# A layer norm's last steps with separate products for values and squares, a one-instruction variance, and centring and scaling moved to VectorE

## The chip, the cores and the metric

The kernel runs on the 8 cores of one Trainium2 chip. Each core has TensorE (matmuls, results to PSUM), VectorE, ScalarE, GpSimd and SyncE (SP, which here issues most transfers); they run side by side and wait for each other by semaphores. In the profile's rows they are called PE, DVE, ACT, POOL and SP. The cores don't exchange data. The metric is the device time of the slowest core in microseconds (us).

## The reference

One step of a one-layer encoder for 1024 prompt positions and 64 sample positions, model width 2048: a projection of the modulated input, two groups of attention heads, an output projection, and a post-norm. The change is in the post-norm alone:

```python
def _layer_norm(x, g, b):
    xf = x.astype(jnp.float32)
    mu = jnp.mean(xf, axis=-1, keepdims=True)
    var = jnp.mean(jnp.square(xf - mu), axis=-1, keepdims=True)
    return ((xf - mu) * lax.rsqrt(var + LN_EPS)).astype(x.dtype) * g + b

def _layer_out(x, oa, ga, ob, gb, gate, w_out, ln_g, ln_b):
    mixed = jnp.concatenate([oa * jax.nn.silu(ga), ob * jax.nn.silu(gb)], axis=-1)
    y = jnp.einsum('btm,md->btd', mixed, w_out)
    return _layer_norm(ALPHA * x + gate[:, None, :] * y, ln_g, ln_b)
```

All numbers are 32-bit floats.

## The kernel before

Each core has its own 136 positions (8 of the sample, 128 of the prompt: ROWS) and computes the whole output for them. The output stands transposed: 16 tiles (KT), each with 128 of the 2048 channels on the partitions and the 136 positions as columns. So the mean over channels is a sum over partitions and tiles, and the norm's gain and offset (lng, lnb) are one number per partition.

The order on each engine is written out by hand, one block of code per engine, with explicit semaphores. An instruction with a wait holds up all that stands behind it on its engine. No scheduler moves anything.

The end of the kernel runs like this. TensorE computes the 16 tiles of the output projection one after the other (L1119, 16 matmuls each, two passes per matmul). VectorE takes each from PSUM in two instructions (L915, for the sample's 8 columns and the prompt's 128, whose gates differ), with `y = psum * gate + alpha_x`, where alpha_x is ALPHA times the input, scaled long before. To keep the sums small, a mean over the first 8 tiles (mean0, L927) is taken off every tile: from the first eight by GpSimd in one instruction (L669), from each of the last eight by VectorE (L929). ScalarE squares each tile into the columns beside it (L600), so that a tile's slice `y[:, j, :]` holds 136 values and 136 squares. GpSimd adds these slices of 272 columns up (y_sum, L674), all but the last one.

Then the sums over partitions: a matmul with a matrix of ones adds y_sum (L1277) and, into the same bank, the last tile's slice (L1279, which waits for the last Square). VectorE makes mean and E[y^2] + EPS out of it (L940, L941), mean^2 (L943) and the variance (L944). ScalarE takes the root (L602), VectorE the reciprocal (L946, rstd).

The 16 tiles are finished in four parts of four (Y_PARTS, 0 to 3), each in three steps: centre (L364, minus mean, one instruction for a part), scale (L372, times rstd, one instruction for a part) and affine (gain and offset per partition, one instruction per tile; L608 on ScalarE, L378 elsewhere). VectorE centres parts 0 and 2 and scales 0, 1 and 2; GpSimd centres 3 and 1 and scales 3; the affine is ScalarE's for 0 and 1, VectorE's for 2 and GpSimd's for 3. SP stores the parts in the order 0, 3, 2, 1 (L435), 272 KB each, and waits for all of them.

## Time and profile before

| | |
|---|---|
| time, median of 2 runs (lowest, highest) | 507.32 us (506.89, 507.74) |
| the profiled execution's own time | 506.54 us |
| its span on the slowest core, core 1 (all cores) | 504.7 us (499.6 to 504.7) |
| busy on core 1: TensorE | 441.6 us (87%) |
| VectorE | 292.3 us (58%) |
| ScalarE | 139.8 us (28%) |
| GpSimd | 116.2 us (23%) |
| the last output-projection matmul ends (core 1) | 488.31 us |
| the last affine ends | 499.90 us |

The span runs from the first to the last instruction of a core; the execution's own time has the launch and the end around it. Busy shares are means over the whole span. The part that the change touches is the last 16 us, and there the rows of single engines in order of time say more than any share: when an instruction starts, how long it takes, and what its engine waited for.

### The profile page before, as it was taken

The page shows a single profiled execution, that of the slowest core. Times are in us where ns is not written, and L with a number is a line of the kernel's source. Part 1 is how long each engine was busy: PE and PEld are TensorE (multiplying, and loading weights), DVE is VectorE, ACT ScalarE, POOL GpSimd, SP SyncE. Part 2 cuts the span into 40 slices and gives each one's busy share as a digit, 9 for nine tenths or more (in the row PEclk, how much of TensorE's full clock was granted, in tenths as well). Part 3 has the DMA queues.
Part 4 walks back from the last instruction along what each step waited for, and adds up shares of the span by engine and source line. Part 5 has one row for each costly group of instructions (what it writes and reads, how often), then busy time and mean ns, then how long its engine had stood idle before and what let it go on. Part 6 is the DMA issues. An engine that isn't in the chain of part 4 may idle for free.

```text
span 504.7 us, 10056 instructions; the slowest of 8 cores (499.6 to 504.7 us)
## 1 busy us (share of the span) xinstructions
PE 441.6 (87%) x4237; PEld 368.3 (73%) x4237; DVE 292.3 (58%) x565; ACT 139.8 (28%) x273; POOL 116.2 (23%) x105
## 2 busy tenths in 40 slices
PE   5529889989998896999999998899699999999970
PEld 1228687877896794589999997896454548999970
DVE  3154574754845751799999999966323533212225
ACT  1033141240340402522212311215534464100122
POOL 0053152350541512000011100310312122002716
PEclk9999898997999998999999999999959999999995
DMA  7999999999999985265999988698328999399302
GB/s 184 324 326 332 322 331 323 339 337 325 338 328 328 336 297 140 83 205 217 303 290 325 276 266 266 188 271 206 98 22 267 294 328 329 149 330 364 132 0 88
DMA packets 25180, 128.78 MB, mean 255 GB/s; under 512 B 2992, under 2 KB 10112, under 8 KB 10672
## 3 DMA queue, kind: packets, MB, share of 16 engines
q1 hardware_dynamic: 19616, 122.15, 72.4%
q10 hardware_dynamic: 5520, 6.00, 7.4%
q8 instruction: 33, 0.54, 0.4%
q14 instruction: 11, 0.09, 0.1%
HBM read 126.48 MB, written 1.66 MB: 254 GB/s over the span
## 4 chain that ended last, share of the span: by engine, by line
PE 50%; DVE 26%; DMA 13%; issue 4%; ACT 2%; POOL 2%; ACTq 1%; SPq 1%; POOLq 0%; DVEq 0%
DMA rows_plain<-in_x_t 13%; PE psum L1119 12%; DVE kept L874 9%; DVE rows_plain L876 9%; PE psum L1109 6%; PE psum L982 4%; PE psum L1009 4%; PE psum L1213 3%; PE psum L1010 3%; PE psum L1011 3%; PE psum L1187 3%; PE psum L1127 3%; PE psum L1160 3%; DVE rows_rounded L719 2%; DVE rows_rounded L717 2%
## 5 line engine op out<-in xcount | busy, mean ns | idle before, releaser
L1109 PEld LDWEIGHTS psum<-kept 128*128 128x128 f32 x1024 | 121.6, 191 | 7.9 <-issue 6.9
L1109 PE MATMUL psum<-kept 128*128 128x136 f32 x1024 | 126.0, 282 | 0.0
L1009 PE MATMUL psum<-weights_rounded,rows_rounded 128*128 128x320 f32 (+3 forms) x224 | 73.8, 329 | 18.5 <-DVE rows_rounded L719 6.6
L659 POOL TENSOR_SCALAR weights_plain<-weights_plain,kept 128x256 f32<-128x256 f32 (+3 forms) x34 | 26.5, 786 | 190.6 <-DVE kept L844 131.1
L1010 PE MATMUL psum<-weights_rounded,rows_rounded 128*128 128x320 f32 (+3 forms) x224 | 69.3, 309 | 0.0
L1011 PE MATMUL psum<-weights_rounded,rows_rounded 128*128 128x320 f32 (+3 forms) x224 | 69.1, 308 | 0.0
L732 DVE TENSOR_TENSOR kept<-kept,psum 128x320 f32<-128x320 f32 (+3 forms) x98 | 42.8, 458 | 44.7 <-PE psum L1011 44.6
L1009 PEld LDWEIGHTS psum<-weights_rounded,rows_rounded 128*128 128x128 f32 (+1 forms) x224 | 42.2, 188 | 27.2 <-issue 10.8
L619 POOL TENSOR_TENSOR weights_rounded<-kept,weights_rounded 128x1096 fp32r<-128x1096 f32 x16 | 41.9, 2640 | 87.5 <-ACT weights_rounded L456 87.5
L1119 PE MATMUL psum<-scoring_plain,kept 128*128 128x136 f32 x512 | 60.5, 279 | 0.0
L1119 PEld LDWEIGHTS psum<-scoring_plain,kept 128*128 128x128 f32 x512 | 59.7, 190 | 0.3 <-issue 0.3
L874 DVE MAX8 kept<-rows_plain 128x8 f32<-128x1024 f32 (+1 forms) x50 | 52.9, 1058 | 1.4
L876 DVE MATCH_REPLACE8 rows_plain<-kept,rows_plain 128x1024 f32<-128x1024 f32 (+1 forms) x50 | 52.0, 1041 | 0.0
L982 PE MATMUL psum<-kept 128*2 128x128 f32 x1024 | 39.2, 307 | 4.1 <-DMA kept<-in_w_ada_first 4.0
L1010 PEld LDWEIGHTS psum<-weights_rounded,rows_rounded 128*128 128x128 f32 (+1 forms) x224 | 42.5, 190 | 0.2
L1011 PEld LDWEIGHTS psum<-weights_rounded,rows_rounded 128*128 128x128 f32 (+1 forms) x224 | 42.4, 189 | 0.2
L456 ACT ACTIVATE weights_rounded<-kept 128x1096 fp32r<-128x1096 f32 x16 | 17.1, 1114 | 91.0 <-DMA kept<-in_w_first 91.0
L559 ACT ACTIVATE weights_plain<-psum 128x512 f32<-128x512 f32 x42 | 23.5, 597 | 51.5 <-PE psum L1187 44.2
L465 ACT ACTIVATE rows_plain<-rows_plain,kept 128x896 f32<-128x896 f32 (+2 forms) x48 | 29.0, 683 | 31.2 <-DMA rows_plain<-in_x_t 25.9
L982 PEld LDWEIGHTS psum<-kept 128*2 128x2 f32 x1024 | 26.5, 93 | 14.9 <-DMA kept<-in_w_ada_first 5.5
L548 ACT ACTIVATE weights_plain<-weights_plain,kept 128x257 f32<-128x257 f32 (+3 forms) x34 | 27.5, 814 | 34.8 <-DVE kept L818 34.2
L915 DVE SCALAR_TENSOR_TENSOR rows_plain<-psum,kept,scoring_plain 128x8 f32<-128x8 f32 (+1 forms) x32 | 7.7, 284 | 36.3 <-PE psum L1119 36.3
(172 smaller groups left out, 447.2 us busy)
## 6 DMA issues: line engine op xcount, KB each, us to landing
kept<-in_w_tiles SPq DMA_DIRECT2D x48, 1024.0 KB, 9.7
kept<-in_w_ada_first SPq DMA_DIRECT2D x32, 1024.0 KB, 15.9
kept<-in_w_ada_gate SPq DMA_DIRECT2D x16, 1024.0 KB, 9.4
rows_plain<-in_x_t SPq DMA_DIRECT2D x8, 1096.0 KB, 23.3
kept<-in_w_first SPq DMA_DIRECT2D x8, 1096.0 KB, 20.7
weights_plain<-bias_lines ACTq DMA_DIRECT2D x16, 256.0 KB, 6.4
scoring_plain<-in_x_rows ACTq DMA_DIRECT2D x1, 1088.0 KB, 10.8
out_y_t<-rows_plain SPq DMA_DIRECT2D x4, 272.0 KB, 2.9
```

The source lines that it names most:

```text
L465: ins = act.activation(x[:, i, a:b], x[:, i, a:b], ACT.Identity, bias=m[:, i, w:w + 1], scale=m[:, PK + i, w:w + 1])
L548: ins = act.activation(v, v, ACT.Exp, scale=-1.0, bias=stat[:, i, w:w + 1], accum_out=stat[:, i, 2 + w:3 + w])
L619: pool.tensor_tensor(w_lo[v % SS], raw, w_hi[v % SS].bitcast(F32), ALU.subtract).then_inc(lo_ready, 1)
L732: dve.tensor_tensor(dst, dst, src, ALU.add).then_inc(kv_read, 1)
L874: dve.max(top, sc).then_inc(step, 1)
L876: dve.match_replace(sc, top, sc, TAKEN).then_inc(step, 1)
L982: ins = pe.matmul(bank(6 + p % 2)[32 * j:32 * j + 2, 0:P], c_t[:, 2 * k:2 * k + 2], w[:, P * j:P * j + P], start=(k == 0), stop=(k == KT - ...
L1009: pe.matmul(Z, hi, w_hi[f][:, c:c + n], start=(i == 0), stop=False)
L1010: pe.matmul(Z, hi, w_lo[f][:, c:c + n], start=False, stop=False)
L1011: ins = pe.matmul(Z, lo, w_hi[f][:, c:c + n], start=False, stop=(i == PK - 1))
L1109: ins = pe.matmul(bank(t % 2)[:, 0:ROWS], w[:, P * k:P * k + P], h_rows[:, k, :], start=(k == 0), stop=(k == KT - 1))
L1119: ins = pe.matmul(out_psum(t)[:, 0:ROWS], w[:, P * k:P * k + P], mixed[:, k, :], start=(k == 0), stop=(k == KT - 1))
```

## The change

The last tile first. Its early mean is taken off alpha_x beforehand by GpSimd (last_less), so VectorE makes it in its final form, and Square waits for that directly (y_made). The product with ones is cut in two, values into bank 6 and squares into bank 7, each of y_sum first and then of the last tile; the last values' product waits only for the tile (y_made), the squares' for Square. VectorE starts with the mean when the values' product is done (y_total); the variance is one instruction, E[y^2] from PSUM times 1/D minus mean^2. EPS is no longer added there but given to the root as its bias, a column that VectorE sets (eps_set).

Then the parts. GpSimd centres part 3 and does nothing else. VectorE scales 3, then centres and scales 0, 1 and 2, and does the affine of 2. ScalarE does the affine of 3, 0 and 1, and then issues the store of part 2 itself; SP stores 3, 0 and 1.

```diff
@@ -297,6 +297,7 @@
     ends_loaded = count("ends_loaded")
     x_scaled, y_made, y_less, y_squared, y_summed = (count(n) for n in ("x_scaled", "y_made", "y_less", "y_squared", "y_summed"))
     early_summed, early_mean, early_read, early_less = (count(n) for n in ("early_summed", "early_mean", "early_read", "early_less"))
+    last_less, y_total, eps_set = count("last_less"), count("y_total"), count("eps_set")
     sums_done, mean_ready, ln_chain, var_ready, std_ready, rstd_ready = \
         (count(n) for n in ("sums_done", "mean_ready", "ln_chain", "var_ready", "std_ready", "rstd_ready"))
     y_centred, y_scaled = ([count(f"{n}{i}") for i in range(len(Y_PARTS))] for n in ("y_centred", "y_scaled"))
@@ -377,6 +378,13 @@
         for j in range(*Y_PARTS[n]):
             ins = engine.tensor_scalar(y[:, j, 0:ROWS], y[:, j, 0:ROWS], lng[:, j:j + 1], lnb[:, j:j + 1], ALU.mult, ALU.add)
         ins.then_inc(y_ready[n], 1)
+
+
+    def store_y(engine, n):
+
+        a, b = Y_PARTS[n]
+        engine.wait_ge(y_ready[n], 1)
+        engine.dma_start(outs["y_t"][:, ROWS * a:ROWS * b].rearrange("p (k n) -> p k n", n=ROWS), y[:, a:b, 0:ROWS]).then_inc(y_stored, 16)
 
 
     @block.sync
@@ -428,11 +436,8 @@
                     sp.dma_start(dst, io[name]).then_inc(more_loaded, 16)
             if kind == "tile" and i < NT and i % 4 == 0:
                 load_sample_tabs(range(i // 2, i // 2 + 2))
-        for n in (0, 3, 2, 1):
-
-            a, b = Y_PARTS[n]
-            sp.wait_ge(y_ready[n], 1)
-            sp.dma_start(outs["y_t"][:, ROWS * a:ROWS * b].rearrange("p (k n) -> p k n", n=ROWS), y[:, a:b, 0:ROWS]).then_inc(y_stored, 16)
+        for n in (3, 0, 1):
+            store_y(sp, n)
         sp.wait_ge(y_stored, 16 * len(Y_PARTS))
         sp.wait_ge(kv_stored, 64)
 
@@ -596,17 +601,22 @@
         act.wait_ge(early_less, 1)
         act.activation(y[:, 0:KT_EARLY, ROWS:], y[:, 0:KT_EARLY, 0:ROWS], ACT.Square).then_inc(y_squared, 1)
         for j in range(KT_EARLY, KT):
-            act.wait_ge(y_less, j + 1 - KT_EARLY)
+            if j == KT - 1:
+                act.wait_ge(y_made, KT)
+            else:
+                act.wait_ge(y_less, j + 1 - KT_EARLY)
             act.activation(y[:, j, ROWS:], y[:, j, 0:ROWS], ACT.Square).then_inc(y_squared, 1)
         act.wait_ge(var_ready, 1)
-        act.activation(rstd, var, ACT.Sqrt).then_inc(std_ready, 1)
-
-        for n in (0, 1):
+        act.wait_ge(eps_set, 1)
+        act.activation(rstd, var, ACT.Sqrt, bias=top8[:, 0:1]).then_inc(std_ready, 1)
+
+        for n in (3, 0, 1):
             a, b = Y_PARTS[n]
             act.wait_ge(y_scaled[n], 1)
             for j in range(a, b):
                 ins = act.activation(y[:, j, 0:ROWS], y[:, j, 0:ROWS], ACT.Identity, bias=lnb[:, j:j + 1], scale=lng[:, j:j + 1])
             ins.then_inc(y_ready[n], 1)
+        store_y(act, 2)
 
 
     @block.gpsimd
@@ -667,6 +677,8 @@
         pool.wait_ge(early_read, 1)
         rows = y[:, 0:KT_EARLY, 0:ROWS]
         pool.tensor_tensor(rows, rows, mean0.unsqueeze(1).broadcast_to([P, KT_EARLY, ROWS]), ALU.subtract).then_inc(early_less, 1)
+        pool.wait_ge(x_scaled, 1)
+        pool.tensor_tensor(alpha_x[:, KT - 1, :], alpha_x[:, KT - 1, :], mean0, ALU.subtract).then_inc(last_less, 1)
         for j in range(KT - 1):
             pool.wait_ge(y_squared, max(1, j + 2 - KT_EARLY))
             if j:
@@ -675,10 +687,7 @@
             else:
                 pool.wait_ge(early_less, 1)
                 pool.tensor_copy(y_sum, y[:, 0, :]).then_inc(y_summed, 1)
-        for n in (3, 1):
-            centre(pool, n)
-        scale(pool, 3)
-        affine(pool, 3)
+        centre(pool, 3)
 
 
     @block.vector
@@ -911,9 +920,13 @@
         for j in range(KT):
             B = out_psum(j)
             dve.wait_ge(tile_done, NT + j + 1)
+            if j == KT - 1:
+                dve.wait_ge(last_less, 1)
             for r, w in ((slice(0, OWN_S), 1), (slice(OWN_S, ROWS), 0)):
                 ins = dve.scalar_tensor_tensor(y[:, j, r], B[:, r], gate_cols[:, j, w:w + 1], alpha_x[:, j, r], ALU.mult, ALU.add)
             ins.then_inc(y_made, 1)
+            if j == KT - 1:
+                break
             dve.wait_ge(y_made, j + 1)
             if j < KT_EARLY:
                 if j == 0:
@@ -928,27 +941,20 @@
                     dve.wait_ge(early_read, 1)
                 dve.tensor_tensor(y[:, j, 0:ROWS], y[:, j, 0:ROWS], mean0, ALU.subtract).then_inc(y_less, 1)
 
-        chained = [0]
-
-        def linked(ins):
-
-            ins.then_inc(ln_chain, 1)
-            chained[0] += 1
-            dve.wait_ge(ln_chain, chained[0])
-
+        dve.memset(top8[:, 0:1], EPS).then_inc(eps_set, 1)
+        dve.wait_ge(y_total, 1)
+        dve.tensor_scalar(mean, bank(6)[:, 0:ROWS], 1.0 / D, None, ALU.mult).then_inc(mean_ready, 1)
+        dve.wait_ge(mean_ready, 1)
+        dve.tensor_tensor(spare, mean, mean, ALU.mult).then_inc(ln_chain, 1)
+        dve.wait_ge(ln_chain, 1)
         dve.wait_ge(sums_done, 1)
-        dve.tensor_scalar(mean, bank(6)[:, 0:ROWS], 1.0 / D, None, ALU.mult).then_inc(mean_ready, 1)
-        linked(dve.tensor_scalar(var, bank(6)[:, ROWS:2 * ROWS], 1.0 / D, EPS, ALU.mult, ALU.add))
-        dve.wait_ge(mean_ready, 1)
-        linked(dve.tensor_tensor(spare, mean, mean, ALU.mult))
-        dve.tensor_tensor(var, var, spare, ALU.subtract).then_inc(var_ready, 1)
+        dve.scalar_tensor_tensor(var, bank(7)[:, 0:ROWS], 1.0 / D, spare, ALU.mult, ALU.subtract).then_inc(var_ready, 1)
         dve.wait_ge(std_ready, 1)
         dve.reciprocal(rstd, rstd).then_inc(rstd_ready, 1)
-        centre(dve, 0)
-        for n in (0, 1):
+        scale(dve, 3)
+        for n in (0, 1, 2):
+            centre(dve, n)
             scale(dve, n)
-        centre(dve, 2)
-        scale(dve, 2)
         affine(dve, 2)
 
 
@@ -1274,9 +1280,13 @@
                 pe.wait_ge(ends_loaded, 16 * 2)
                 pe.matmul(bank(1)[:, 0:ROWS], ones, y_early, start=True, stop=True).then_inc(early_mean, 1)
         pe.wait_ge(y_summed, KT - 1)
-        pe.matmul(bank(6)[:, 0:2 * ROWS], ones, y_sum, start=True, stop=False)
+        pe.wait_ge(gate_copied, 1)
+        pe.matmul(bank(6)[:, 0:ROWS], ones, y_sum[:, 0:ROWS], start=True, stop=False)
+        pe.matmul(bank(7)[:, 0:ROWS], ones, y_sum[:, ROWS:], start=True, stop=False)
+        pe.wait_ge(y_made, KT)
+        pe.matmul(bank(6)[:, 0:ROWS], ones, y[:, KT - 1, 0:ROWS], start=False, stop=True).then_inc(y_total, 1)
         pe.wait_ge(y_squared, 1 + KT - KT_EARLY)
-        pe.matmul(bank(6)[:, 0:2 * ROWS], ones, y[:, KT - 1, :], start=False, stop=True).then_inc(sums_done, 1)
+        pe.matmul(bank(7)[:, 0:ROWS], ones, y[:, KT - 1, ROWS:], start=False, stop=True).then_inc(sums_done, 1)
 
 
 # ---- launch: the eight cores' inputs laid out, and their results joined ----
```

On VectorE the end of the program, from behind the last tile's L915 (L926 in the changed kernel) on, reads like this before; rows_plain holds y, the sums and the moments, kept the constants, and 128x4x136 is a part of four tiles:

```order
L929 TENSOR_TENSOR rows_plain<-rows_plain 128x136 [waits y_made]
L940 TENSOR_SCALAR rows_plain<-psum 128x136 [waits sums_done]
L941 TENSOR_SCALAR rows_plain<-psum 128x136
L943 TENSOR_TENSOR rows_plain<-rows_plain 128x136 [waits mean_ready,ln_chain]
L944 TENSOR_TENSOR rows_plain<-rows_plain 128x136 [waits ln_chain]
L946 RECIPROCAL rows_plain<-rows_plain 128x136 [waits std_ready]
L364 TENSOR_TENSOR rows_plain<-rows_plain 128x4x136 [waits var_ready,mean_ready]
L372 TENSOR_TENSOR rows_plain<-rows_plain 128x4x136 [waits y_centred0,rstd_ready]
L372 TENSOR_TENSOR rows_plain<-rows_plain 128x4x136 [waits y_centred1,rstd_ready]
L364 TENSOR_TENSOR rows_plain<-rows_plain 128x4x136 [waits var_ready,mean_ready]
L372 TENSOR_TENSOR rows_plain<-rows_plain 128x4x136 [waits y_centred2,rstd_ready]
```

and like this in the changed kernel (L365 centres, L373 scales):

```order
L944 MEMSET kept 128x1
L946 TENSOR_SCALAR rows_plain<-psum 128x136 [waits y_total]
L948 TENSOR_TENSOR rows_plain<-rows_plain 128x136 [waits mean_ready]
L951 SCALAR_TENSOR_TENSOR rows_plain<-psum,rows_plain 128x136 [waits sums_done,ln_chain]
L953 RECIPROCAL rows_plain<-rows_plain 128x136 [waits std_ready]
L373 TENSOR_TENSOR rows_plain<-rows_plain 128x4x136 [waits y_centred3,rstd_ready]
L365 TENSOR_TENSOR rows_plain<-rows_plain 128x4x136 [waits var_ready,mean_ready]
L373 TENSOR_TENSOR rows_plain<-rows_plain 128x4x136 [waits y_centred0,rstd_ready]
L365 TENSOR_TENSOR rows_plain<-rows_plain 128x4x136 [waits var_ready,mean_ready]
L373 TENSOR_TENSOR rows_plain<-rows_plain 128x4x136 [waits y_centred1,rstd_ready]
L365 TENSOR_TENSOR rows_plain<-rows_plain 128x4x136 [waits var_ready,mean_ready]
L373 TENSOR_TENSOR rows_plain<-rows_plain 128x4x136 [waits y_centred2,rstd_ready]
```

Two small operations have left the front, and one centring and one scaling have come in behind the reciprocal; the four instructions of the affine of part 2 end both lists.

On ScalarE the same place, from the last Square on, in the changed kernel; L611 is the root with the table load that it needs, L617 the affine, L387 the store of part 2:

```order
L608 ACTIVATE rows_plain<-rows_plain 128x136 [waits y_made]
L611 ACT_TABLE_LOAD [waits eps_set]
L611 ACTIVATE rows_plain<-rows_plain,kept 128x136 [waits var_ready]
L617 ACTIVATE rows_plain<-rows_plain,kept 128x136 [waits y_scaled3]
L617 ACTIVATE rows_plain<-rows_plain,kept 128x136 x3
L617 ACTIVATE rows_plain<-rows_plain,kept 128x136 [waits y_scaled0]
L617 ACTIVATE rows_plain<-rows_plain,kept 128x136 x3
L617 ACTIVATE rows_plain<-rows_plain,kept 128x136 [waits y_scaled1]
L617 ACTIVATE rows_plain<-rows_plain,kept 128x136 x3
L387 DMA out_y_t<-rows_plain 128x4x136 [waits y_ready2]
```

Of the root's two waits the one for epsilon stands on the table load and the one for the variance on the root itself; before, the load had no wait. Part 3's affine and a store have been added.

## Rows read from the trace of the kernel before

**Rows 1.** Spans and granted clock of all cores, the slowest core's row

```profile
core 1: 504.7 us, clock 0.958
```

**Rows 2.** Chain that ended last, from 455 on: start us, us, what

```profile
462.35 25.96 PE psum L1119 x224
...
497.97 1.93 POOL rows_plain L378 x3
```

**Rows 3.** Timeline of VectorE: start us, us, engine line op out<-in xcount [idle before <-releaser]

```profile
488.33 0.48 DVE L915 SCALAR_TENSOR_TENSOR rows_plain<-psum,kept,scoring_plain 128x8 f32<-128x8 f32 x2 [2.89 <-PE psum L1119]
488.85 0.30 DVE L929 TENSOR_TENSOR rows_plain<-rows_plain 128x136 f32<-128x136 f32 x1
490.32 0.30 DVE L940 TENSOR_SCALAR rows_plain<-psum 128x136 f32<-128x136 f32 x1 [1.17 <-PE psum L1279]
...
491.88 1.00 DVE L946 RECIPROCAL rows_plain<-rows_plain 128x136 f32<-128x136 f32 x1 [0.38 <-ACT rows_plain L602]
492.80 0.75 DVE L364 TENSOR_TENSOR rows_plain<-rows_plain 128x544 f32<-128x544 f32 x1
493.65 3.43 DVE L372 TENSOR_TENSOR rows_plain<-rows_plain 128x544 f32<-128x544 f32 x2
497.01 0.71 DVE L364 TENSOR_TENSOR rows_plain<-rows_plain 128x544 f32<-128x544 f32 x1
497.83 0.73 DVE L372 TENSOR_TENSOR rows_plain<-rows_plain 128x544 f32<-128x544 f32 x1
498.59 1.15 DVE L378 TENSOR_SCALAR rows_plain<-rows_plain,kept 128x136 f32<-128x136 f32 x4
```

**Rows 4.** Timeline of ScalarE at the end, its last affine cut at four instructions

```profile
489.19 0.32 ACT L600 ACTIVATE rows_plain<-rows_plain 128x136 f32<-128x136 f32 x1 [3.39 <-DVE rows_plain L929]
489.52 1.28 ACT L602 ACT_TABLE_LOAD   x1
491.53 0.32 ACT L602 ACTIVATE rows_plain<-rows_plain 128x136 f32<-128x136 f32 x1 [0.72 <-DVE rows_plain L944]
...
495.35 1.68 ACT L608 ACTIVATE rows_plain<-rows_plain,kept 128x136 f32<-128x136 f32 x4 [3.51 <-DVE rows_plain L372]
```

**Rows 5.** Timeline of GpSimd, and of line L674 all durations (min/median/max)

```profile
466.87 0.41 POOL L677 COPY rows_plain<-rows_plain 128x272 f32<-128x272 f32 x1 [1.21 <-ACT rows_plain L597]
...
L674 POOL TENSOR_TENSOR rows_plain<-rows_plain x14: 757/759/762, 467.4 to 485.9; 128x272 f32<-128x272 f32 x14
...
491.64 1.33 POOL L364 TENSOR_TENSOR rows_plain<-rows_plain 128x544 f32<-128x544 f32 x1 [5.01 <-DVE rows_plain L944]
494.70 1.80 POOL L372 TENSOR_TENSOR rows_plain<-rows_plain 128x544 f32<-128x544 f32 x1
```

**Rows 6.** The stores: last three issues in the timeline; line L435, issue ns, landing

```profile
499.93 1.53 SPq L435 DMA_DIRECT2D out_y_t<-rows_plain  x3
...
L435 SPq DMA_DIRECT2D out_y_t<-rows_plain x4: 390/452/547, 497.1 to 500.9; - x4
...
DMA to landing us min/median/max: 2.5/2.9/3.4
```

**Rows 7.** TensorE: the last product in the timeline; lines L1277 and L1275, ns

```profile
489.56 0.72 PE L1279 MATMUL psum<-rows_plain,weights_plain 128*128 128x272 f32 x2 [0.80 <-ACT rows_plain L600]
...
L1277 PE MATMUL psum<-rows_plain,weights_plain x2: 392/392/393, 488.1 to 488.4; 128*128 128x272 f32 x2
...
L1275 PE MATMUL psum<-rows_plain,weights_plain x2: 279/279/279, 462.0 to 462.1; 128*128 128x136 f32 x2
```

**Rows 8.** Timeline of ScalarE, an earlier table load and the function behind it

```profile
276.44 1.28 ACT L539 ACT_TABLE_LOAD   x1
277.74 1.11 ACT L539 ACTIVATE rows_plain<-rows_plain 128x1088 f32<-128x1088 f32 x1
```

**Rows 9.** The page's DMA issues by line: count, KB each, median us to landing

```profile
weights_plain<-bias_lines ACTq DMA_DIRECT2D x16, 256.0 KB, 6.4
```

**Rows 10.** Line L484, an output stored from ScalarE's queue at 189.5

```profile
DMA to landing us min/median/max: 2.5/2.5/2.5
```

## The prediction

> **What bounds the kernel now.** I read the spans of the cores first. Core 1 is the slowest at 504.7 us [rows 1], and its profiled execution took 506.54 us, 1.84 us more than the span. The two timed runs have a median of 507.32 us, 0.78 us above that execution; I make the sum in the trace and carry its difference to the median.
>
> Then the chain of work that ended last. Up to 488.31 it is an unbroken run of output-projection matmuls on TensorE, and at its far end stands GpSimd's affine (L378), ending at 499.90 [rows 2]. The change touches nothing ahead of the last tile that this chain runs through, so everything is decided in the 16.4 us between 488.31 and 504.7. I read these engine by engine in the timeline.
>
> VectorE [rows 3]: the last tile is taken from PSUM (L915, to 488.81), centred by the early mean (L929), and then VectorE waits 1.17 us for the sums. L940 to L944 make mean and variance from 490.32 on. The reciprocal starts at 491.88. After it, look at the multiplications by 1/std (L372): the first two take 3.43 us together, the third 0.73 us, though all three have one shape. During the first two GpSimd ran two-input operations on the same kind of tiles; during the third it ran its affine, which has one tensor input. So two engines hold each other up there. ScalarE [rows 4]: the last Square, a table load of 1.28 us, Sqrt at 491.53, and an affine that begins only at 495.35, since it waits for the first multiplication. GpSimd [rows 5]: 1.33 us for its first centring, and 1.80 us for its multiplication from 494.70, beside VectorE's long ones. Stores [rows 6]: one had left earlier, three go out back to back from 499.93 on, and the span ends 4.77 us after that.
>
> **The change, part by part.** All times are on core 1's clock.
>
> *The last tile.* GpSimd takes the early mean from the last slice of alpha_x beforehand, so L929 (0.30 us with a gap on each side) leaves the path: Square starts at 488.85 instead of 489.19 and ends at 489.17. The added GpSimd operation on 136 columns lies behind its large subtraction, where GpSimd then sits idle for 1.21 us before L677; an addition on 272 columns took 0.76 us [rows 5], twice the work, so this costs nothing. Without that cover it would delay the sums' chain by at most 0.76 us, which has slack too, for TensorE reaches L1277 long after.
>
> *Two products instead of one.* Before, one product of 272 columns (two passes) waited for Square and took 0.72 us from 489.56. A pass of 272 columns is shown with 392 ns and one of 136 with 279 ns [rows 7], so a 136-column product takes about 0.72 - 2 x 0.113 = 0.49 us. The values' product no longer waits for Square: 0.05 us after L915 it runs from 488.86 to 489.35. The squares' product starts at 489.22 and ends at 489.71. The two added passes for y_sum stand where TensorE waits anyway.
>
> *Mean and variance.* VectorE starts 0.04 us after the product: mean 489.39 to 489.69 (0.30, as L940), its square 489.72 to 490.02, and the variance in one instruction, 490.05 to 490.35. For this last one no row has the shape; the bounds are 0.30 (L940) and 0.48 (both pieces of L915), and I take 0.30, since one instruction on 136 columns does what L915 does in two on 8 and on 128. The squares' product is done 0.3 us ahead, so it waits for nobody. The memset of epsilon lies in the wait for the values' product.
>
> *Sqrt.* It could start at 490.38, but its table load starts at 489.18, right behind Square, and takes 1.28 us: Sqrt starts at 490.48. In the new order the load itself carries the wait for epsilon, set just behind L915, and not the one for the variance; were it the latter, 1.28 us would be added. Bias is now a column of SBUF: between 0.32 us (Sqrt before) and 0.42 us (one of L608's four in 1.68 us, with scale and bias as columns) I take 0.40. The reciprocal then starts at 490.91, 0.97 us earlier than before.
>
> *Centring part 3.* GpSimd starts 0.11 us after ScalarE could see the variance (491.53 to 491.64 before), at 490.49, and with 1.33 us is done at 491.82. The reciprocal's result is there at 491.91. So VectorE's first multiplication starts at 491.94 with both just present. If GpSimd were slower by more than 0.1 us, it would set the end.
>
> *Centring and scaling by VectorE alone.* GpSimd is now idle, so I take the undisturbed rows: 0.83 us from the start of a centring to that of its multiplication (0.82 and 0.85 shown), and 0.66 us from a multiplication to the next centring (0.73 less the 0.07 by which L364 at 497.01 starts before the one ahead of it ends). From 491.94: three times (0.66 + 0.83) to the last multiplication at 496.41, 0.76 more to the affine at 497.17, and 1.15 us for it: VectorE ends at 498.32. Before, GpSimd ended at 499.90. So VectorE does more work and still ends 1.6 us sooner: 0.97 from the earlier reciprocal, the rest because nothing waits for GpSimd.
>
> *Affine by ScalarE.* Its three groups of 1.68 us start when the multiplications of parts 3, 0 and 1 are done: 492.71, and then one behind the other, so they end at 494.39, 496.07 and 497.75. That is before VectorE's end; if each of the twelve instructions were 0.05 us slower, ScalarE would be the last.
>
> *Stores.* Parts 3 and 0 leave early. SP issues part 1 at 497.78, ScalarE part 2 at 498.35. Before, three transfers were left behind the last affine; now one, with another half under way. Bounds: 4.77 us from the last ready part to the span's end, as with three, and 2.9 us (the shortest landing, 2.5, and 0.4 for the end: the last store was issued at 500.9, landed at most 3.4 later, and the span ended at 504.7). I take the median landing of 2.9 plus 0.4: 501.65. That the second queue belongs to ScalarE brings nothing by itself: SP's issue of about 0.45 us would be over by then.
>
> *Sum.* 504.7 - 501.65 = 3.05, about 3.1 us: 1.0 to the reciprocal, 0.6 in the normalisation, 1.5 in the stores. 506.54 - 3.1 = 503.4 by the profiled execution; by the median of the runs 507.32 - 3.1 = 504.2. With the unknown terms at their bad ends (stores 1.5 worse, variance 0.18 longer, Sqrt 0.02) the gain is 1.4 us, at their good ends 3.5.
>
> **A rule against it.** ScalarE's earlier loads show what a switch of tables costs: a load at 276.44 of 1.28 us, and the function that needed it starts at 277.74, 1.30 us after the load's start [rows 8]. This price is in the sum. The Trainium skill (ScalarE: Activation LUTs, "What ACT_TABLE_LOAD costs") puts a whole switch at about 2.66 us, a load and a drain of 1.38 us. By that Sqrt would not start before 491.84, an estimate from that page, and the gain would shrink by 1.36 us; the row at 277.74 disagrees.
>
> **The rivals.**
> (a) The table switch becomes the wait. Before, Sqrt started 2.01 us after its load's start, hidden behind the variance; whether it could have started sooner this stage doesn't show. If it needs all 2.01, it starts at 491.19, and everything behind is 0.71 us later: 504.9. For it: nothing covers the load's end any more. Against: the 1.30 us at 277.74. By the Trainium skill's 2.66 us for a switch (the same page and section) the time would be 505.6, an estimate; at 277.74 the trace disagrees.
> (b) Mean and variance get no shorter (the two products hold each other up, or the variance waits for the squares). The reciprocal stays at 491.88, and 0.97 us are lost: 505.2. Against: 0.3 us of slack at the squares' product.
> (c) Slower than before: the long multiplications are not GpSimd's doing but come with ScalarE working beside VectorE on the same tiles. Then all four take 1.72 us (3.43 / 2), 0.99 more each, 3.96 in all: 508.2. It decides from 0.78 us more each on, where the gain is gone. Against: centring and multiplication at 497.01 and 497.83 took 0.71 and 0.73 with ScalarE's affine on.
> (d) ScalarE's store lands late: its transfers of 256 KB landed after 6.4 us in the median [rows 9]. 498.35 + 6.4 + 0.4 = 505.15, or 507.8: no gain. Against: those ran beside the weights' stream and in small pieces; an output of ScalarE's queue (L484) landed in 2.5 us [rows 10].
>
> **How the numbers follow.** The forecast has 0.70, (a) 0.10, (b) 0.09, (c) 0.03, (d) 0.04, and 0.04 is for what I don't see. The predicted time is 504.2. Its own gain of 1.4 to 3.5 us gives 503.8 to 505.9, and the runs' own level, 506.54 to 507.74 so far, adds about 0.8 below. (a) and (b) lie inside, (c) and (d) don't. The range is 502.9 to 506.0. Two per cent, about what a measurement of this kernel can tell from no change, is 10.1 us; no case comes near it, since the whole stretch from the last product at 489.56 to the end is 15.1 us: faster 0.01, same 0.98, slower 0.01.
>
> **What would show it.** Right: Square within 0.1 us of L915's end; 1.5 us from there to the variance's end; Sqrt directly behind its load; every multiplication near 0.73 us; parts 3 and 0 stored before VectorE ends; the end about 3.3 us after VectorE's last affine. Wrong: a multiplication beyond 1 us, a gap between the load's end and Sqrt, GpSimd's centring ending after the reciprocal, or a landing above 4 us for ScalarE's store.

## The result, and the profile after

The changed kernel takes 504.62 us in the median, the kernel before 507.92 in the same comparison: a ratio of 0.993 with a 95% interval of 0.9908 to 0.9952. So it is faster by 0.5 to 0.9%, which is no difference by a bar of 2%. Forecast were 504.2 us in a range of 502.9 to 506.0.

The spans of single cores scatter by more than that (498.0 to 503.2 us in the profiled execution), since each reaches the last tile at another time. What the change touches is seen more sharply in the *stretch* of a core, from the start of VectorE's first instruction on the last tile (L915, L926 in the changed kernel) to the end of the span. Up to the last affine the engines agree on all eight cores within 0.03 us; only the landing of the stores scatters. All figures of this table come from the traces and are medians of the eight cores in us, counted from that instruction. Spans are read to 0.1 us, so the last two columns hold to about 0.05. The experiments below are entered too.

| kernel | reciprocal starts | last affine ends | from there to the span's end | stretch |
|---|---|---|---|---|
| before | 3.54 | 11.56 | 5.11 | 16.67 |
| changed | 2.59 | 9.91 | 3.42 | 13.33 |
| front_only | 2.59 | 10.51 | 5.12 | 15.63 |
| end_only | 3.54 | 11.02 | 3.40 | 14.43 |
| load_waits | 3.86 | 11.18 | 3.16 | 14.34 |
| early_root | 2.52 | 9.91 | 3.47 | 13.38 |
| pool_two | 2.59 | 14.16 | 2.94 | 17.10 |
| pool_one | 2.59 | 13.54 | 3.30 | 16.84 |
| dve_all | 2.79 | 10.11 | 3.29 | 13.41 |
| sp_stores | 2.59 | 9.91 | 3.15 | 13.07 |
| halves | 2.59 | 9.91 | 2.74 | 12.65 |
| halves_timed | 2.59 | 9.91 | 2.77 | 12.68 |
| halves_moved | 2.59 | 9.66 | 3.23 | 12.90 |
| changed_again | 2.59 | 9.92 | 3.29 | 13.21 |

The times of pool_two, pool_one, early_root and the first run of halves are not compared, because many executions beside them ran at a lower granted clock; their stretches are. Of load_waits, sp_stores and dve_all, which have one timed execution each, only the trace is read.

The timeline of the changed kernel on its slowest core, core 2, answers to [rows 3], [rows 4], [rows 5] and [rows 7]; start us, us, engine, line, operation, then the idle time before and what ended it:

```profile
489.91 0.48 DVE L926 SCALAR_TENSOR_TENSOR rows_plain<-psum,kept,scoring_plain 128x8 f32<-128x8 f32 x2 [2.89 <-PE psum L1125]
...
490.43 0.32 ACT L608 ACTIVATE rows_plain<-rows_plain 128x136 f32<-128x136 f32 x1 [3.06 <-DVE rows_plain L926]
...
490.45 0.50 PE L1287 MATMUL psum<-rows_plain,weights_plain 128*128 128x136 f32 x2
490.76 1.28 ACT L611 ACT_TABLE_LOAD   x1
...
490.80 0.50 PE L1289 MATMUL psum<-rows_plain,weights_plain 128*128 128x136 f32 x2
490.98 0.30 DVE L946 TENSOR_SCALAR rows_plain<-psum 128x136 f32<-128x136 f32 x1 [0.58 <-PE psum L1287]
491.32 0.30 DVE L948 TENSOR_TENSOR rows_plain<-rows_plain 128x136 f32<-128x136 f32 x1
491.65 0.30 DVE L951 SCALAR_TENSOR_TENSOR rows_plain<-psum,rows_plain 128x136 f32<-128x136 f32 x1
492.06 0.41 ACT L611 ACTIVATE rows_plain<-rows_plain,kept 128x136 f32<-128x136 f32 x1
492.10 1.33 POOL L365 TENSOR_TENSOR rows_plain<-rows_plain 128x544 f32<-128x544 f32 x1 [3.89 <-DVE rows_plain L951]
492.50 1.00 DVE L953 RECIPROCAL rows_plain<-rows_plain 128x136 f32<-128x136 f32 x1 [0.54 <-ACT rows_plain L611]
493.53 0.73 DVE L373 TENSOR_TENSOR rows_plain<-rows_plain 128x544 f32<-128x544 f32 x1
494.18 0.72 DVE L365 TENSOR_TENSOR rows_plain<-rows_plain 128x544 f32<-128x544 f32 x1
494.30 4.81 ACT L617 ACTIVATE rows_plain<-rows_plain,kept 128x136 f32<-128x136 f32 x12 [1.83 <-DVE rows_plain L373]
495.00 0.73 DVE L373 TENSOR_TENSOR rows_plain<-rows_plain 128x544 f32<-128x544 f32 x1
...
498.70 1.13 DVE L379 TENSOR_SCALAR rows_plain<-rows_plain,kept 128x136 f32<-128x136 f32 x4
499.86 0.38 ACTq L387 DMA_DIRECT2D out_y_t<-rows_plain  x1
```

The two products run almost side by side, VectorE waits 0.58 us for the sums instead of 1.17, the variance is there at 491.95, and the root starts at 492.06, 0.02 us behind its load. From 493.53 to 499.83 VectorE waits for no other engine; three times it stands still for about 0.1 us behind a centring of its own. Its four multiplications, the line's view, against [rows 3], where two took 3.43 us together:

```profile
L373 DVE TENSOR_TENSOR rows_plain<-rows_plain x4: 727/727/727, 493.5 to 497.9; 128x544 f32<-128x544 f32 x4
```

In the chain of work that ended last, the end now reads, where [rows 2] ended in GpSimd's affine:

```profile
490.76 1.28 ACT L611
492.04 0.01 issue
492.06 0.42 ACT rows_plain L611
492.47 0.02 issue
492.50 1.01 DVE rows_plain L953
...
499.31 0.52 DVE rows_plain L379 x2
```

GpSimd is not in it any more, but ScalarE's table load is. The stores, against [rows 6], from the line's view (issue, landing):

```profile
L387 SPq DMA_DIRECT2D out_y_t<-rows_plain x3: 372/390/394, 496.0 to 499.1; - x3
L387 ACTq DMA_DIRECT2D out_y_t<-rows_plain x1: 384/384/384, 499.9 to 499.9; - x1
...
DMA to landing us min/median/max: 2.4/2.7/2.9
```

Three are issued before VectorE has ended; behind it stands one.

### The profile page after: what moved, and what is told of

The parts are those of the page before. It is cut to its first block, busy times and chain, and to the rows that moved or that the text cites. A ratio compares the mean times of both kernels' runs of the same rounds, so it can differ in the third digit from the quotient of the medians.

```text
span 503.2 us, 10067 instructions; the slowest of 8 cores (498.0 to 503.2 us)
## 1 busy us (share of the span) xinstructions
PE 442.5 (88%) x4241; PEld 371.2 (74%) x4241; DVE 289.0 (57%) x566; ACT 141.0 (28%) x277; POOL 108.4 (22%) x100
## 4 chain that ended last, share of the span: by engine, by line
PE 50%; DVE 27%; DMA 13%; issue 4%; ACT 3%; ACTq 1%; SPq 1%; POOL 0%; DVEq 0%
PE psum L1125 12%; DMA rows_plain<-in_x_t 10%; DVE kept L883 9%; DVE rows_plain L885 9%; PE psum L1115 7%; PE psum L988 5%; PE psum L1015 4%; DMA kept<-in_w_ada_first 3%; PE psum L1193 3%; PE psum L1017 3%; PE psum L1016 3%; PE psum L1219 3%; PE psum L1133 3%; PE psum L1166 3%; DVE rows_rounded L728 2%
## 5 line engine op out<-in xcount | busy, mean ns | idle before, releaser
L1115 PEld LDWEIGHTS psum<-kept 128*128 128x128 f32 x1024 | 123.9, 194 | 8.1 <-issue 7.3
L1115 PE MATMUL psum<-kept 128*128 128x136 f32 x1024 | 127.8, 285 | 0.0
L1015 PEld LDWEIGHTS psum<-weights_rounded,rows_rounded 128*128 128x128 f32 (+1 forms) x224 | 42.6, 190 | 27.6 <-issue 10.8
L1016 PEld LDWEIGHTS psum<-weights_rounded,rows_rounded 128*128 128x128 f32 (+1 forms) x224 | 43.0, 192 | 0.2
L1017 PEld LDWEIGHTS psum<-weights_rounded,rows_rounded 128*128 128x128 f32 (+1 forms) x224 | 42.8, 191 | 0.2
L1193 PE MATMUL psum<-kept,weights_plain 128*128 128x128 f32 x160 | 24.9, 297 | 4.5 <-POOL weights_plain L669 4.1
```

The source lines that it names most:

```text
L1015: pe.matmul(Z, hi, w_hi[f][:, c:c + n], start=(i == 0), stop=False)
L1016: pe.matmul(Z, hi, w_lo[f][:, c:c + n], start=False, stop=False)
L1017: ins = pe.matmul(Z, lo, w_hi[f][:, c:c + n], start=False, stop=(i == PK - 1))
L1115: ins = pe.matmul(bank(t % 2)[:, 0:ROWS], w[:, P * k:P * k + P], h_rows[:, k, :], start=(k == 0), stop=(k == KT - 1))
L1193: ins = pe.transpose(B[:, P * b:P * b + P], pr[:, a:a + P], ident)
```

## The experiments

The theory was that the gain is three terms that add up: a reciprocal 1 us earlier, a normalisation without GpSimd in its way, and fewer transfers behind the last affine. The rivals were that one of these hangs on another, that GpSimd was not what got in the way, and that the table load or ScalarE's store take something back.

**Half of the change at a time.** front_only is the changed kernel with the parts divided and stored as before:

```diff
-        for n in (3, 0, 1):
+        for n in (0, 3, 2, 1):
             store_y(sp, n)
...
-        for n in (3, 0, 1):
+        for n in (0, 1):
             a, b = Y_PARTS[n]
             act.wait_ge(y_scaled[n], 1)
...
-        store_y(act, 2)
...
-        centre(pool, 3)
+        for n in (3, 1):
+            centre(pool, n)
+        scale(pool, 3)
+        affine(pool, 3)
...
-        scale(dve, 3)
-        for n in (0, 1, 2):
-            centre(dve, n)
-            scale(dve, n)
+        centre(dve, 0)
+        for n in (0, 1):
+            scale(dve, n)
+        centre(dve, 2)
+        scale(dve, 2)
         affine(dve, 2)
```

> The changed kernel's sums, mean, variance and root, but centring, scaling, affine and stores divided as before. Measured is the stretch from VectorE's first instruction on the last tile to the span's end: 16.37 us before on core 1 (median of the eight cores 16.67), 13.29 in the changed kernel's slowest core (median 13.32). Theory (the gain is three terms that add up: 1.0 us to the reciprocal, 0.6 in the normalisation, 1.5 in the stores): only the first is left, so the reciprocal starts 2.6 us after that instruction instead of 3.55 and the stretch is 15.7 in the median, the two multiplications by 1/std again take 3.4 us together. Rival (the front's gain is swallowed because GpSimd, which starts earlier too, is what the end hangs on): the reciprocal is earlier but the stretch stays above 16.3.

Measured: reciprocal at 2.59, stretch 15.63, so 1.04 us gained; ratio 0.9965 (0.9935 to 0.9995). The long multiplications are back, two in 3.43 us with GpSimd's beside them:

```profile
492.04 3.43 DVE L373 TENSOR_TENSOR rows_plain<-rows_plain 128x544 f32<-128x544 f32 x2
493.08 1.80 POOL L373 TENSOR_TENSOR rows_plain<-rows_plain 128x544 f32<-128x544 f32 x1
```

end_only is the reverse: sums, mean, variance and root as before, the parts as in the changed kernel. Of its difference from the changed kernel these lines show the two products joined again and the variance in two operations; the rest of the front goes back with them.

```diff
-        pe.matmul(bank(6)[:, 0:ROWS], ones, y[:, KT - 1, 0:ROWS], start=False, stop=True).then_inc(y_total, 1)
...
-        pe.matmul(bank(7)[:, 0:ROWS], ones, y[:, KT - 1, ROWS:], start=False, stop=True).then_inc(sums_done, 1)
+        pe.matmul(bank(6)[:, 0:2 * ROWS], ones, y[:, KT - 1, :], start=False, stop=True).then_inc(sums_done, 1)
...
+        dve.tensor_tensor(var, var, spare, ALU.subtract).then_inc(var_ready, 1)
```

> The sums, mean, variance and root as before, but centring, scaling, affine and stores divided as in the changed kernel. Theory: the second and third term are left, 2.1 us, so the stretch is 14.6 in the median of the cores and the reciprocal starts 3.55 us after VectorE's first instruction on the last tile, as before; all four multiplications take 0.73 us. Rival (the new division pays only because the variance comes early, since GpSimd's one centring would otherwise come late): VectorE waits for GpSimd's centring and the stretch stays above 15.2.

Measured: stretch 14.43, 2.24 us gained; ratio 0.9935 (0.9903 to 0.9966). The last affine ends at 11.02, and from there 3.40 us pass, as in the whole change. The two halves make 1.04 + 2.24 = 3.28 of the whole's 3.34: the terms add up. A little of the rival is there as well:

```profile
491.51 1.00 DVE L943 RECIPROCAL rows_plain<-rows_plain 128x136 f32<-128x136 f32 x1 [0.38 <-ACT rows_plain L607]
492.70 0.73 DVE L373 TENSOR_TENSOR rows_plain<-rows_plain 128x544 f32<-128x544 f32 x1 [0.19 <-POOL rows_plain L365]
```

With the old front VectorE waits 0.19 us for GpSimd's centring. Both start behind the variance; the way to the reciprocal is shorter there, with a root of 0.32 us and its load long done, and the centring is not.

**Is it GpSimd?** pool_two gives GpSimd something to do behind its centring, in a region that nobody reads any more:

```diff
         centre(pool, 3)
+        for n in range(4):
+            part = mixed[:, 4 * n:4 * n + 4, :]
+            pool.tensor_tensor(part, part, alpha_x[:, 4 * n:4 * n + 4, :], ALU.subtract)
```

> The changed kernel, and behind its one centring GpSimd does four more subtractions of 544 columns on tiles that nobody needs any more (in another region than y). In the changed kernel VectorE's last affine ends 9.91 us after its first instruction on the last tile, on every core. Theory (VectorE's two-input operations and GpSimd's hold each other up, whatever tiles they work on): each of the four costs VectorE about 1 us, its multiplications and centrings beside them take 1.6 to 1.9 us instead of 0.73, and its end moves to about 13.9; the whole gain of the change is gone. Rival (GpSimd was no cause, the long multiplications before came from ScalarE or from the tiles): VectorE's end stays at 9.9.

Measured, timelines of VectorE and GpSimd on core 0:

```profile
490.87 1.76 DVE L373 TENSOR_TENSOR rows_plain<-rows_plain 128x544 f32<-128x544 f32 x1
492.56 1.85 DVE L365 TENSOR_TENSOR rows_plain<-rows_plain 128x544 f32<-128x544 f32 x1
494.51 1.67 DVE L373 TENSOR_TENSOR rows_plain<-rows_plain 128x544 f32<-128x544 f32 x1
496.10 1.85 DVE L365 TENSOR_TENSOR rows_plain<-rows_plain 128x544 f32<-128x544 f32 x1
498.05 0.73 DVE L373 TENSOR_TENSOR rows_plain<-rows_plain 128x544 f32<-128x544 f32 x1
...
490.73 6.64 POOL L693 TENSOR_TENSOR scoring_plain<-scoring_plain 128x544 f32<-128x544 f32 x4
```

Four GpSimd instructions make four of VectorE's long, multiplications and centrings alike; the fifth is short again. VectorE's end moves from 9.91 to 14.16, and the stretch of 17.10 is longer than before the change. Different tiles, no dependency, ScalarE the same: it is the two engines working at one time, and rival (c) of the prediction falls.

pool_one asks which of GpSimd's operations do that:

```diff
         centre(pool, 3)
+        for part in (mixed, alpha_x):
+            pool.tensor_scalar(part, part, ALPHA, 1.0, ALU.mult, ALU.mult)
```

> The changed kernel, and behind its one centring GpSimd multiplies two regions of 2176 columns that nobody needs any more by a constant, 2.0 us each: operations with one tensor input. Theory of the prediction (two-input work on GpSimd is what gets in the way, since VectorE ran at full speed beside GpSimd's affine): VectorE's end stays at 9.9 us after its first instruction on the last tile. Rival (any GpSimd work on tiles gets in the way, and before the affine only came after VectorE each time): two of VectorE's operations wait up to 2 us each, and its end moves to 12.5 to 14.

Measured on core 3:

```profile
485.33 4.44 POOL L692 TENSOR_SCALAR scoring_plain<-scoring_plain 128x2176 f32<-128x2176 f32 x2
485.35 2.56 DVE L373 TENSOR_TENSOR rows_plain<-rows_plain 128x544 f32<-128x544 f32 x1
487.83 2.51 DVE L365 TENSOR_TENSOR rows_plain<-rows_plain 128x544 f32<-128x544 f32 x1
...
490.44 0.73 DVE L373 TENSOR_TENSOR rows_plain<-rows_plain 128x544 f32<-128x544 f32 x1
```

Here the prediction's reading falls. Operations with a single tensor input hold VectorE up as well: GpSimd's first one runs for 2.0 us from 485.33, and the multiplication that starts 0.02 us after it ends 0.6 us behind its end. The two of them move VectorE's end from 9.91 to 13.54, 1.8 us each. So the number of inputs is not why the third multiplication of the kernel before was short [rows 3]; there GpSimd's affine was the one that took longer. Line L378 of the kernel before:

```profile
L378 POOL TENSOR_SCALAR rows_plain<-rows_plain,kept x4: 512/728/1353, 496.6 to 499.4; 128x136 f32<-128x136 f32 x4
```

The same instruction took 0.51 us at its shortest, 1.35 while VectorE's centring at 497.01 was running, and 0.92 beside the third multiplication itself. The Trainium skill (SBUF — State Buffer, "Who interferes with whom") says it this way: a VectorE instruction with two SBUF inputs contends with a GpSimd instruction that reads SBUF, and the order of issue decides which of the two is blocked. Both runs agree: GpSimd's instruction starts first, and VectorE's takes 1.76 us for 0.73 in the one and 2.56 for 0.73 in the other. In the kernel before, the order of the starts alone doesn't decide: the affine starts at 496.62, during VectorE's multiplication and ahead of the centring at 497.01, and it is still the affine that takes longer. Why it gave way, no run here shows.

dve_all takes GpSimd out of the end altogether: VectorE centres part 3 too, while it waits for the root.

```diff
-        centre(pool, 3)
...
+        centre(dve, 3)
         dve.wait_ge(std_ready, 1)
```

> The changed kernel with part 3 centred by VectorE too, between the variance and the reciprocal, where it waits for the root, so that GpSimd has no part in the end. Theory (GpSimd's centring runs in a gap of VectorE's that is almost as long as the centring itself): the reciprocal starts 0.2 us later than 2.59 us after VectorE's first instruction on the last tile, and the first multiplication and VectorE's end are later by no more than 0.25 us, so the stretch is 13.5 in the median. Rival (GpSimd's centring still saves a whole centring of VectorE): the end is 0.7 us later.

Measured: reciprocal at 2.79, last affine at 10.11, both 0.20 us later; stretch 13.41. GpSimd's remaining part is worth 0.2 us at the last affine.

**The table load.** load_waits only changes the order in which the root's two waits are written:

```diff
-        act.wait_ge(var_ready, 1)
         act.wait_ge(eps_set, 1)
+        act.wait_ge(var_ready, 1)
         act.activation(rstd, var, ACT.Sqrt, bias=top8[:, 0:1]).then_inc(std_ready, 1)
```

> The changed kernel with the root's two waits written in the other order, so that the wait for the variance stands on the table load and not on the root. Theory: the load starts only after the variance, at about 2.08 us behind VectorE's first instruction on the last tile instead of 0.85, and everything behind is later by the load less the 0.1 us that the root waits for it now: the stretch grows by 1.2 us to 14.5. Rival (a table load is done in the shadow of the wait or costs more than its 1.28 us, up to 2.66 us with a drain): no difference, or 2.5 us.

Measured on core 3:

```profile
494.12 0.30 DVE L951 SCALAR_TENSOR_TENSOR rows_plain<-psum,rows_plain 128x136 f32<-128x136 f32 x1
494.49 1.28 ACT L611 ACT_TABLE_LOAD   x1 [1.29 <-DVE rows_plain L951]
...
495.79 0.41 ACT L611 ACTIVATE rows_plain<-rows_plain,kept 128x136 f32<-128x136 f32 x1
```

The load now comes after the variance, and the reciprocal starts at 3.86 instead of 2.59, 1.27 us later; so does the last affine (11.18 for 9.91). The stretch grew by 1.0 only, since the stores landed faster in this execution. In both orders the wait that is written first stayed with the root, and the one written second stood on the load that is put ahead of it.

early_root loads the table before the last tile:

```diff
             if j == KT - 1:
+                act.activation(stat[:, 0, 0:1], stat[:, 0, 2:3], ACT.Sqrt)
                 act.wait_ge(y_made, KT)
```

> The changed kernel with one more root of a single column by ScalarE ahead of the last Square, so that the table is loaded before the last tile comes and no load stands between Square and the root. Theory (the load is hardly later than the variance, and GpSimd's centring is done just before the reciprocal): the root starts 0.1 us earlier, the reciprocal too, and VectorE's first multiplication comes at most 0.05 us earlier, since GpSimd's centring ends 3.52 us after VectorE's first instruction on the last tile; the end stays within 0.1 us of 9.91. Rival (the switch of tables costs more than its load, so the root was late): the root starts 0.3 us earlier or more, and GpSimd's centring becomes the wait.

Measured on core 3:

```profile
488.87 0.30 DVE L952 SCALAR_TENSOR_TENSOR rows_plain<-psum,rows_plain 128x136 f32<-128x136 f32 x1
489.20 0.41 ACT L612 ACTIVATE rows_plain<-rows_plain,kept 128x136 f32<-128x136 f32 x1 [1.24 <-DVE rows_plain L952]
489.31 1.33 POOL L365 TENSOR_TENSOR rows_plain<-rows_plain 128x544 f32<-128x544 f32 x1 [3.89 <-DVE rows_plain L952]
...
490.74 0.72 DVE L373 TENSOR_TENSOR rows_plain<-rows_plain 128x544 f32<-128x544 f32 x1
```

The root starts 0.33 us after the variance does instead of 0.41, the reciprocal 0.07 us earlier, and nothing comes of it: the multiplication starts 0.10 us after GpSimd's centring has ended, at 3.61 as before, and the last affine ends at 9.91. The load had cost 0.08 us, hidden by the centring. The rival (a) of the prediction falls: in load_waits, where nothing covers the load, the root starts 1.30 us after its load's start, at 495.79. The Trainium skill puts a switch of tables at about 2.66 us (ScalarE: Activation LUTs, "What ACT_TABLE_LOAD costs"); as a wait these are nowhere to be seen in this trace.

**The stores.** sp_stores gives part 2 back to SP:

```diff
-        for n in (3, 0, 1):
+        for n in (3, 0, 1, 2):
             store_y(sp, n)
-        store_y(act, 2)
```

> The changed kernel with part 2 stored by SP instead of ScalarE. Theory: SP's issue of part 1 is over before part 2 is ready, so the stretch stays within 0.15 us of 13.3. Rival (a second queue makes the last two transfers run side by side and is worth something): the stretch grows by 0.4 us or more.

Measured: engines the same to 0.01 us, stretch 13.07, a little outside the 0.15 us around 13.3 that were forecast. It is 0.26 us shorter than the changed kernel's and 0.14 shorter than changed_again's. The landing of ScalarE's store was 2.6 to 3.2 us over the cores of these two, SP's four in sp_stores had a median of 2.4 to 2.7, so no verdict goes below 0.3 us. The 0.4 us that the rival asked for are not there: no gain by the second queue shows.

halves sends parts 1 and 2 in two pieces each:

```diff
-        engine.wait_ge(y_ready[n], 1)
+        for a, b in ([(first, end)] if n in (3, 0) else [(first, end - HALF[n]), (end - HALF[n], end)]):
+            engine.wait_ge(y_ready[n], b - first)
...
-                ins = act.activation(y[:, j, 0:ROWS], y[:, j, 0:ROWS], ACT.Identity, bias=lnb[:, j:j + 1], scale=lng[:, j:j + 1])
-            ins.then_inc(y_ready[n], 1)
+                act.activation(y[:, j, 0:ROWS], y[:, j, 0:ROWS], ACT.Identity, bias=lnb[:, j:j + 1], scale=lng[:, j:j + 1]).then_inc(y_ready[n], 1)
```

The transfer of tiles a to b stands in the loop, every affine instruction of VectorE counts y_ready up too, and HALF is 2 for both parts.

> The changed kernel with parts 1 and 2 stored in halves of two tiles, each as soon as its two affines are done. In the changed kernel 3.42 us (median of the cores) pass between the last affine's end and the span's end. Theory (of these, the last transfer's own time counts, and that part 1's was under way ahead of it): with half the bytes left behind the last affine the end comes 0.5 to 0.8 us sooner, so the stretch is about 12.7 us in the median of the cores. Rival (the end of a store is a fixed time, whatever its size): it stays at 13.3, or grows by the issues added.

Measured: last affine at 9.91 as ever, 2.74 us from there, stretch 12.65: 0.68 gained. So what passes behind the last affine, the third term of the sum, depends on the size of the last pieces. Once more, for the time:

> The version with halved stores and the parts as in the changed kernel once more, for its time. Its stretch was 12.65 us in the median of the cores against 13.33 in the changed kernel and 16.67 before. Theory (the stretch is all that differs): 4.0 us less than before, a ratio of 0.992, and 0.7 us less than the changed kernel. Rival (the last transfers only looked shorter, since landing times scatter by 0.6 us between cores and executions): the stretch is back at 13.2.

Measured: stretch 12.68, time 502.96 us against 507.14, ratio 0.9906 (0.988 to 0.9932). The interval overlaps with the changed kernel's, so that halves is faster than it shows in the traces alone. Its stores landed, in the page's view of the issues on core 3, 136 KB each for the pieces:

```profile
out_y_t<-rows_plain SPq DMA_DIRECT2D x2, 272.0 KB, 2.5
out_y_t<-rows_plain SPq DMA_DIRECT2D x2, 136.0 KB, 2.0
out_y_t<-rows_plain ACTq DMA_DIRECT2D x2, 136.0 KB, 2.2
```

halves_moved also moves a tile from VectorE's affine to ScalarE's, so that both end together; the changed kernel was timed beside it.

```diff
-Y_PARTS = [(0, 4), (4, 8), (8, 12), (12, 16)]
-HALF = {1: 2, 2: 2}
+Y_PARTS = [(0, 4), (4, 9), (9, 12), (12, 16)]
+HALF = {1: 2, 2: 1}
```

> The changed kernel with its parts cut at tiles 0, 4, 9, 12 and 16, so that ScalarE's affine has 13 tiles and VectorE's 3, and with parts 1 and 2 stored in two pieces each, the last of one tile. Theory (the end is VectorE's affine, with ScalarE 0.7 us ahead of it, and behind it the last transfer): VectorE ends 9.6 us after its first instruction on the last tile instead of 9.9, ScalarE at 9.6 instead of 9.2, and behind them 2.6 to 2.7 us pass as with halves: the stretch is about 12.3 us in the median of the cores, 4.3 less than before the change, or a ratio of 0.9915. Rival (ScalarE becomes the end, or its store waits behind its own affine): ScalarE ends after 9.9 and the stretch stays above 12.6.

> The changed kernel itself, timed beside the version with smaller last pieces and the kernel before. Theory: a stretch of 13.3 us in the median of the cores, as seen, and a ratio to before of about 0.9935 (3.3 us of 507).

Measured: ScalarE ends at 9.66 and VectorE at 9.65, as expected, but then 3.23 us pass instead of 2.7; stretch 12.90 for a forecast of 12.3, ratio 0.9935 (0.9907 to 0.9963). The changed kernel beside it: stretch 13.21, ratio 0.9943 (0.9903 to 0.9983). Ending together was no merit: the last affine comes 0.25 us sooner than in halves, and the end does not. Part 1's last piece, which SP issued at 9.22 in halves, is issued at 9.69 now. And ScalarE's queue issues the last piece, of one tile, only at 9.85, 0.2 us after it is ready, because its issue of the piece before runs until 9.81. This last piece has half the bytes of that in halves and landed no sooner, after 2.6 us in the median of the cores for 2.3; on core 3:

```profile
out_y_t<-rows_plain ACTq DMA_DIRECT2D x1, 68.0 KB, 2.5
```

So bytes alone don't set the landing; no run separates the causes, and the 0.25 us between 12.90 and 12.65 lie inside the scatter. Of the versions tried, halves has the shortest stretch.

## Why the prediction was right, and where not

**The place.** No shift shows ahead of the last tile: it starts at 486.1 us before and at 486.5 in the changed kernel, in the median of cores that lie 5 us apart. The stretch fell from 16.37 on core 1 to 13.29 on core 2, 3.08 us for a forecast of 3.05. By the median of the cores it is 3.34, by the medians of the times 3.30. The interval of the ratio stands for 2.4 to 4.7 us, so that the times come so close to the forecast is in part luck; the stretches carry the account.

**The reciprocal, 0.97 us earlier.** It was 0.95 (3.54 to 2.59), and front_only shows it alone. Its terms came out close to the forecast: Square 0.04 us after L926's end, a product of 0.50 for an estimate of 0.49, the variance in 0.30 (the lower of its bounds) and ready 1.56 us after L926's end, for a forecast of 1.54; a root of 0.41 for 0.40.

**The table load.** It ends 0.09 us after the variance, where 0.11 was forecast, and the wait for epsilon stands on it; load_waits shows what the other order would have cost, 1.27 us for an estimate of 1.28.

**GpSimd's centring and the reciprocal just present.** Forecast were 3.49 and 3.58 us after L926's start; it was 3.52 and 3.59, and early_root shows that 0.1 us less on one side gains nothing. The added subtraction for the last tile was hidden, with 0.47 us in the gap where it was looked for:

```profile
467.19 0.47 POOL L681 TENSOR_TENSOR scoring_plain<-scoring_plain,rows_plain 128x136 f32<-128x136 f32 x1
468.43 0.41 POOL L689 COPY rows_plain<-rows_plain 128x272 f32<-128x272 f32 x1 [0.78 <-ACT rows_plain L602]
```

**VectorE alone.** Last affine at 9.91 for a forecast of 9.99. The step that failed stands in the first part, not in the sum: the third multiplication was taken for short because GpSimd's affine "has one tensor input". pool_one shows that such an operation holds VectorE up as well; in the kernel before it was the affine that took longer. The undisturbed rows were the right ones all the same, because GpSimd does nothing at all there now, so the forecast did not hang on the wrong reason. Had the change left one-input operations of 2.0 us on GpSimd, VectorE's end would have come 1.8 us later for each, as in pool_one.

**The stores, 1.5 us.** They gave 1.69 in the median of the cores (5.11 to 3.42), 3.37 us on the slowest core for a forecast of 3.3. The traces part this gain, which the prediction took as one. Before, SP's last issue started 1.0 us after the last affine (500.9 for 499.90 on core 1), behind two others, and landed after 3.7 us in the median of the cores; ScalarE's starts 0.03 us after it and landed after 3.0. So 1.0 us went with the issues in a row, which SP began only with part 3, last of all to be ready, though part 1 had been ready for 1.1 us, and 0.7 us with the landing. No run changes SP's order alone. halves shows that the size of the last pieces counts too, and sp_stores no gain by the second queue.

**ScalarE** ended 0.7 us ahead of VectorE, at 9.19 for 9.42: its twelve instructions overlap by 0.09 us each, at the joins of the groups too, and took 4.81 us, where the prediction had added three groups of 1.68.

The rivals (a) and (c) fell by runs, (b) by the timeline: the squares' product ended at 491.30 and the variance only started at 491.65. Of (d), ScalarE's store landed in 2.9 us and not in 6.4.

## What to carry to other kernels

Before an elementwise tail is shared between VectorE and GpSimd, look in the trace whether the same operation is longer while both run: here VectorE alone, with part 3's affine moved to ScalarE, had the last affine sooner than the two together (at 10.11 in dve_all, 10.51 in front_only), and 0.2 us is all that GpSimd's remaining share was worth. At a kernel's end, look when the last store is issued and how much is still to move then: three issues in a row behind the last affine went with 1.0 us, smaller last pieces gained 0.7 us, and letting two engines finish together gained nothing more. Where an instruction needs a table load, look which of its waits stands on the load.

## What the runs showed of the hardware that was not expected

A GpSimd instruction with one tensor input (a multiplication of 2176 columns by a constant, 2.0 us) delays a two-input VectorE instruction on other tiles by almost its whole length: 2.56 us for 0.73. In the other direction GpSimd's affine on 136 columns took 1.35 us instead of 0.51 beside a VectorE centring. VectorE's one-input reciprocal took 1.00 us beside GpSimd's centring (changed kernel), 1.00 us after it (load_waits) and 0.99 us without it (dve_all), so it is not delayed. The landing of the same store scatters by 0.6 us (2.6 to 3.2, in load_waits) between the cores of one execution, while the engines' own times repeat within 0.05 us.
